# The 64 sample rows of an eight-core hybrid-decoder kernel: branches woven into the first prompt block's period, dense part run beside the last prompt block's

**Trace summary.** How to read it: one execution, slowest core, us unless ns; L and a number is a source line. 1 busy time by engine, 2 the same in 40 slices (tenths; PEclk the granted TensorE clock), 3 DMA queues, 4 the chain that set the end, 5 groups by cost and what they waited for, 6 DMA issues and landing times.

```text
span 1874.5 us, 33531 instructions; the slowest of 8 cores (1861.0 to 1874.5 us)
## 1 busy us (share of the span) xinstructions
PE 1499.0 (80%) x13424; PEld 731.4 (39%) x13424; DVE 849.2 (45%) x1517; ACT 737.1 (39%) x1344; POOL 68.1 (4%) x112
## 2 busy tenths in 40 slices
PE   5684778979798889797899697978997854889945
PEld 2323633433354434343444243334442312454432
DVE  1565434356544252656353526483444255443331
ACT  3553434446334343563243426542432234411221
POOL 1000000000000000000000100000001001000000
PEclk9685568979899989798999798989997876899967
DMA  9942025964458444122122442221313846113397
GB/s 201 238 126 58 2 91 107 216 161 135 136 128 202 138 148 163 68 91 90 56 105 102 157 146 102 96 70 68 114 58 110 270 157 176 68 46 135 112 307 243
DMA packets 41605, 243.52 MB, mean 130 GB/s; under 512 B 4720, under 2 KB 5104, under 8 KB 22128
## 3 DMA queue, kind: packets, MB, share of 16 engines
q1 hardware_dynamic: 21024, 138.12, 20.9%
q0 software_dynamic: 15824, 71.80, 17.6%
q10 hardware_dynamic: 4608, 31.46, 5.0%
HBM read 227.49 MB, written 48.44 MB: 147 GB/s over the span
## 4 chain that ended last, share of the span: by engine, by line
PE 61%; DVE 16%; ACT 9%; DMA 8%; issue 6%; SPq 0%; ACTq 0%; DVEq 0%; POOL 0%; POOLq 0%
PE ps L1040 13%; PE ps L1028 10%; PE ps L996 8%; PE ps L604 4%; PE ps L717 4%; DMA sb_yring<-wbf 3%; PE ps L1007 2%; DMA sb_xring<-wbfx 2%; PE ps L805 1%; PE ps L696 1%; PE ps L685 1%; PE ps L793 1%; PE ps L881 1%; DVE sb_arx L1541 1%; PE ps L781 1%
## 5 line engine op out<-in xcount | busy, mean ns | idle before, releaser
L1028 PE MATMUL ps<-sb_hT,sb_yring 128*128 128x512 bf16 (+1 forms) x1280 | 277.0, 371 | 10.6 <-DMA sb_yring<-wbf 7.3
L1040 PE MATMUL ps<-sb_yring,sb_ary 128*128 128x512 bf16 (+1 forms) x1088 | 269.3, 396 | 12.6 <-DMA sb_yring<-wbf 7.7
L1667 DVE TENSOR_TENSOR sb_ary<-sb_ary 128x512 bf16<-128x512 f32 (+1 forms) x160 | 95.2, 596 | 163.4 <-ACT sb_ary L1345 162.5
L1028 PEld LDWEIGHTS ps<-sb_hT,sb_yring 128*128 128x128 bf16 x1280 | 109.7, 106 | 141.3 <-issue 52.5
L1345 ACT ACTIVATE sb_ary<-ps 128x512 f32<-128x512 f32 (+1 forms) x160 | 83.2, 522 | 191.2 <-PE ps L1028 190.1
L996 PE MATMUL ps<-sb_hT,sb_yring 128*128 128x512 bf16 (+1 forms) x640 | 140.8, 369 | 20.8 <-DMA sb_yring<-wbf 10.2
L1040 PEld LDWEIGHTS ps<-sb_yring,sb_ary 128*128 128x128 bf16 (+1 forms) x1088 | 102.7, 101 | 136.3 <-issue 38.5
L1642 DVE SCALAR_TENSOR_TENSOR sb_ary<-sb_ary,ps 128x512 f32<-128x512 f32 (+1 forms) x80 | 47.5, 594 | 218.6 <-PE ps L996 190.4
L1674 DVE TENSOR_TENSOR sb_ary<-sb_ary,ps 128x512 f32<-128x512 f32 (+1 forms) x68 | 46.7, 687 | 151.2 <-PE ps L1040 151.1
L717 PE MATMUL ps<-sb_hT,sb_xring 128*128 128x512 bf16 (+1 forms) x448 | 92.0, 363 | 19.0 <-DVE sb_arx L1471 10.5
L604 PE MATMUL ps<-sb_hT,sb_xring 128*128 128x512 bf16 (+1 forms) x448 | 89.5, 348 | 16.6 <-DMA sh_s<-sb_arx 5.6
(11 more groups left out here) (277 smaller groups left out, 2313.3 us busy)
## 6 DMA issues: line engine op xcount, KB each, us to landing
sb_yring<-wbf SPq DMA_DIRECT2D x72, 1024.0 KB, 5.5
sb_xring<-wbfx ACTq DMA_DIRECT2D x28, 1024.0 KB, 6.1
sb_yring<-wbf SPq DMA_DIRECT2D x32, 768.0 KB, 6.0
sb_yring<-wy POOLq DMA_DIRECT2D x18, 1024.0 KB, 11.7
wbf<-sb_yring SPq DMA_DIRECT2D x18, 1024.0 KB, 5.5
sb_ary<-xp POOLq DMA_DIRECT2D x16, 512.0 KB, 7.4
y_p<-sb_ary POOLq DMA_DIRECT2D x16, 512.0 KB, 4.8
sb_yring<-wy POOLq DMA_DIRECT2D x8, 768.0 KB, 9.5
```

The lines of the kernel that those rows point to most:

```text
L1028: m = e.matmul(p, wu[:, k, (fb % 4) * 128:(fb % 4 + 1) * 128], h[:, k, 0:n], start=k == 0, stop=k == 7)
L1040: m = e.matmul(p, Y.aT[:, k, i * 128:i * 128 + r], wd[k // 8][:, k % 8, :], start=k == 0, stop=k == 15)
L1667: e.tensor_tensor(Y.aT[:, s % 16, 0:n], rl, rl, ALU.mult)._wait_ge(*on("rl", b, s)).then_inc(*inc("aT", b, s))
```

**Starting point.**

| | before |
|---|---|
| median of 3 runs (lowest to highest), us | 1879.09 (1878.85 to 1883.09) |
| the profiled execution's own time, us | 1876.18 |
| its span (slowest core), us | 1874.5 |
| spans of the 8 cores, us | 1861.0 to 1874.5 |
| mean granted TensorE clock, by core | 0.856 to 0.863 |
| busy: PE, DVE, ACT | 80%, 45%, 39% |
| chain that ended last: PE, DVE, ACT, DMA, issue | 61%, 16%, 9%, 8%, 6% |
| moved between device memory and the core | 243.52 MB |

**Computes.**

```
h = RMSNorm(x);  u = h @ W_in            # 1024 -> 5888 columns: HGRN2 | RWKV-7 | gates
o_a, S_a = hgrn2(u_a, S_a)               # 4 heads, state 128x128, chunks of 64 rows
o_b, S_b = rwkv7(u_b, h_prev, S_b)       # 8 heads, state 64x64, delta rule, chunks of 64 rows
x = x + (sigmoid(g_a) * (o_a @ W_a) + sigmoid(g_b) * (o_b @ W_b)) @ W_out
x = x + relu(RMSNorm(x) @ W_up)^2 @ W_down          # 1024 -> 4096 -> 1024
y = RMSNorm(x)
# returned: y, S_a, S_b and the last h of each sequence, for the prompt and for the samples
```

**Change tried.** The samples are no longer a period of their own. Their branch part is issued in period 0 with that of group 0: norms and projections in alternation (`together`), then a step of the sample HGRN2 states for every fourth step of the prompt's, then the sample's h1 and recurrence beside the prompt's recurrence at 0.8 steps for each (`beside`); what is left of the second sequence when the first has ended is issued after it. The sample branch gets PSUM banks 5 to 7, its own small transposed tiles, and buffers in memory that is idle in period 0: the dense arena, the dense weight slots and the second transposed block. So the first four dense weight pieces, which were loaded at the start, are now loaded as those slots come free. The sample's four h1 weight pieces are read a second time, as bf16. The dense part of the samples is issued in alternation with that of group 3, on the same weight pieces, in the branch's former banks and arena; its tile steps come in the fourth of four steps. After group 3's branch no branch runs any more. Loads and stores of the HGRN2 sample states, and loads and stores of the RWKV-7 ones, move from GpSimd's queue to SyncE's.

```diff
-NBLK = 5
+NBLK = 4
...
+Banks = collections.namedtuple("Banks", "x kt su att ms rb n2 pd pa rn bs var gate lag")
+PROMPT_BANKS = Banks((0, 1), (2, 3), (2, 3), 4, 4, (2, 3), (4, 0), (2, 0), (3, 0), (4, 0), (2, 3), 4, (2, 3), 2)
+SAMPLE_BANKS = Banks((5, 6), (7, 7), (6, 7), 6, 6, (7, 7), (7, 192), (7, 0), (7, 64), (7, 128), (6, 6), 7, (6, 6), 1)
...
+def beside(main, extra, rate, behind=0):
+    credit = 0.0
+    for k, _ in enumerate(main):
+        if k >= behind:
+            credit += rate
+        while credit >= 1.0:
+            next(extra, None)
+            credit -= 1.0
+    for _ in extra:
+        pass
+HGRN_PROJECTIONS = 17
+STATE_RATE, STATE_BEHIND = 0.25, 10
+RWKV_RATE = 0.8
+def first_period(norm, hgrn, h1, rwkv, a, s):
+    for _ in together(norm(a), norm(s)):
+        pass
+    ha, hs = hgrn(a), hgrn(s)
+    for _ in together(itertools.islice(ha, HGRN_PROJECTIONS), itertools.islice(hs, HGRN_PROJECTIONS)):
+        pass
+    beside(itertools.chain(ha, h1(a)), hs, STATE_RATE, STATE_BEHIND)
+    beside(rwkv(a), itertools.chain(h1(s), rwkv(s)), RWKV_RATE)
...
+        hTs = sb("hTs", [128, 8, 80], BF16)
+        oTs = sb("oTs", [128, 8, 64], BF16)
...
+        YR = [r[:].bitcast(F32) for r in yring]
+        HT1 = hT[1][:].rearrange("p k c -> p (k c)").bitcast(F32)
...
+            A = Arena(ary, 3072)
+            B.s0b, B.vbd, B.csts = v16(A.bf(2048)), v16(A.bf(2048)), A.bf(2048)
+            B.s0f = [v16(YR[0]), v16(YR[1])]
...
+        def sample_rwkv_buffers(n):
+            B, A = SimpleBuffers(), Arena(ary, 2048)
+            B.at, B.rt, B.bt, B.kt, B.pT, B.vT = (v4(A.bf(4 * n)) for _ in range(6))
+            B.twa, B.sgd = A.bf(n), A.bf(n)
...
+            A = Arena(HT1, 2048)
+            B.tile = [tile_buffers(A)]
+            B.R = heads(A.bf(512))
+            A = Arena(ary, 4096, 2048)
+            B.Xb, B.Ub = heads(A.bf(512)), heads(A.bf(512))
+            B.LM = [pairs_of(A.bf(1024)) for _ in range(2)]
+            B.G_tm = A.f32(512)
+            A = Arena(ary, 8192, 4096)
+            B.s0n = [v16(A.f32(1024)) for _ in range(4)]
+            A = Arena(ary, YA, 8192)
+            B.esel, B.GtT = A.f32(1024), v4(A.f32(256))
+            A = Arena(YR[0], 2048)
+            B.hsb = [A.bf(2048).rearrange("p (b k) -> p b k", b=16) for _ in range(2)]
+            A = Arena(YR[1], 2048)
+            B.s0c, B.atm = (v16(A.bf(1024)) for _ in range(2))
+            B.bdb, B.bdk = B.s0c, B.atm
+            B.csts = A.bf(2048)
+            return B
...
+        YS.small, YS.banks = (24, 25, 26, 27), (0, 1, 2)
...
+            if b == 0 and p < 3:
+                b = SAMPLE
...
+            if b == NBLK - 1:
+                b = SAMPLE
...
+        x_order = [(SAMPLE, p) for p in range(4, NX)] + [(b, p) for b in range(1, NBLK) for p in range(NX)]
...
+            b = min(b, NBLK - 1)
             return on(f"{'yring' if b else 'ycast'}{(b * NY + p) % YSLOTS}", b, p)
...
+            for p in (2, 3):
+                sp_keep_x(e, p)
+            sp_hgrn_state_in(e, 0)
+            sp_hgrn_state_in(e, 1)
+            for p in (0, 1, 4, 5, 6, 7):
+                sp_keep_x(e, p)
+            for j in range(4):
+                e.wait_ge(*on("hst_dve.s0", j))
+                e.dma_start(out=hg_s[:, j, :, :].rearrange("b k v -> k b v"), in_=HB[SAMPLE].s0f[j % 2]).then_inc(*land(f"o_hgs{j % 2}", *([j] if j < 2 else [])))
+                if j < 2:
+                    sp_hgrn_state_in(e, j + 2)
+            for p in (4, 5):
+                name, *key = x_done(0, p)
+                e.wait_ge(*on(name, *key))
+                e.wait_ge(*on(f"kept{p}"))
+            for q in range(4):
+                e.dma_start(out=RB[SAMPLE].s0n[q], in_=swk[:, 2 * q:2 * q + 2, :, :].rearrange("b h i k -> (h i) b k")).then_inc(*land(f"s0n{q}"))
+            after_hgrn(e, GR[SAMPLE])
+            e.dma_start(out=RB[SAMPLE].esel[0:64, :], in_=esel_d).then_inc(*land("esel"))
+            for p in (2, 3):
+                sp_keep_y(e, p)
+            for q in range(4):
+                e.wait_ge(*on("states_dve.wk", q, 1))
+                e.dma_start(out=wk_s[:, 2 * q:2 * q + 2, :, :].rearrange("b h i k -> (h i) b k"), in_=RB[SAMPLE].s0n[q]).then_inc(*land(f"o_wks{q}"))
+            for p in (0, 1, *range(YSLOTS, NY)):
+                sp_keep_y(e, p)
             for n in range(NY, NBLK * NY):
...
+            for b in range(NBLK):
+                if b:
                     pool_res_in(e, GR[b - 1])
+                if b == 1:
+                    for p in range(YSLOTS, NY):
+                        pool_y_cast(e, p)
+                if b == 3:
+                    e.wait_ge(*on("hf", 15))
+                    e.dma_start(out=sh_p, in_=N.hf[127:128, :]).then_inc(*land("o_shp"))
+                if b == 0:
+                    e.wait_ge(*on("v_mm", 0, 3))
+                    e.wait_ge(*on("kept3"))
+                    e.dma_start(out=HB[SAMPLE].csts, in_=csts_d).then_inc(*land("csts_h"))
+                    pool_y_cast(e, 2)
+                    pool_y_cast(e, 3)
+                    after_hgrn(e, GR[SAMPLE])
+                    e.dma_start(out=RB[SAMPLE].csts, in_=csts_d).then_inc(*land("csts_r"))
+                    pool_y_cast(e, 0)
+                if b + 1 < NBLK:
+                    pool_norm_in(e, GR[b + 1])
+                if b == 0:
+                    pool_y_cast(e, 1)
                 if b:
                     pool_y_out(e, GR[b - 1])
+            e.wait_ge(*on("Sh", 31))
+            e.dma_start(out=hg_p.rearrange("h k v -> k h v"), in_=Sh[:]).then_inc(*land("o_hgp"))
+            e.wait_ge(*on("wkp_sb"))
+            e.dma_start(out=wk_p.rearrange("h i k -> i h k"), in_=RB[0].ysq[0][0:64, :].rearrange("p (h k) -> p h k", h=8)).then_inc(*land("o_wkp"))
+            pool_res_in(e, GR[NBLK - 1])
+            e.wait_ge(*on("oTb", NBLK - 1, 3))
+            e.dma_start(out=YS.xres[0:64, 0, :], in_=xs).then_inc(*land("xres_s", SAMPLE))
+            pool_y_out(e, GR[NBLK - 1])
+            pool_y_out(e, GR[SAMPLE])
...
+                e.wait_ge(*(on("states_pe.wk_q", 7) if p else on("states_pe.xa", 3)))
...
+                return M.banks[k % 3]
+            if g.is_s:
+                e.wait_ge(*on("oTb", NBLK - 1, 3))
+                e.wait_ge(*on("wkp_sb"))
+            elif b == 0:
+                e.wait_ge(*on("oTb", SAMPLE, 3))
+            else:
                 e.wait_ge(*on("xr5", b - 1, 1, 1, len(GR[b - 1].tiles) - 1))
             e.wait_ge(*on("oTa", b, 3))
             e.wait_ge(*on("oTb", b, 3))
...
+        tile_steps = lambda g: (None, None, None, 0) if g.is_s else range(4)
...
         def pe(e):
             for name in ("cst", "zero"):
                 e.wait_ge(*on(name))
-            for b in range(NBLK + 1):
-                run_period(pe_branch(e, GR[b]) if b < NBLK else (), pe_dense(e, GR[b - 1]) if b else iter(()))
+            first_period(*(functools.partial(f, e) for f in (pe_norm, pe_hgrn, pe_h1, pe_rwkv)), GR[0], GR[SAMPLE])
+            for b in range(1, NBLK):
+                run_period(pe_branch(e, GR[b]), pe_dense(e, GR[b - 1]))
+            for _ in together(pe_dense(e, GR[NBLK - 1]), pe_dense(e, GR[SAMPLE])):
+                pass
...
+            if b == 0:
+                for q in range(4):
+                    e.wait_ge(*on(f"o_wks{q}"))
```

More of the change, by code:

```diff
@@ L2 @@
 import contextlib
+import functools
 import itertools
@@ L290, in hgrn_buffers @@
             B.lg = two(A.f32, n)
-            B.v_tm, B.kt_tm = [A.bf(512) for _ in range(ntile)], [A.bf(512) for _ in range(ntile)]
+            B.v_tm, B.kt_tm = four(A.bf, 512), four(A.bf, 512)
             B.att = [v4(A.bf(512)) for _ in range(2)]
@@ L298, in hgrn_buffers @@
             A = Arena(arx, XA, start)
[L299 to L302, removed]
-            return B
[L305 to L323, removed]
+            B.sq = four(A.f32, 512)
@@ new lines, in hgrn_buffers, with sample_norm_buffers, sample_hgrn_buffers @@
+            return B
+        YR = [r[:].bitcast(F32) for r in yring]
+        HT1 = hT[1][:].rearrange("p k c -> p (k c)").bitcast(F32)
+        def sample_norm_buffers():
+            B = SimpleBuffers()
+            A = Arena(YR[0], 2048)
+            B.xin = two(A.f32, 1024)
+            A = Arena(YR[1], 2048)
+            B.hb = two(A.bf, 1024)
+            B.hf = A.f32(1024)
+            return B
+        NS = sample_norm_buffers()
+        def sample_hgrn_buffers(n):
+            B, A = SimpleBuffers(), Arena(HT1, 2048)
+            B.qtT, B.ktT = v4(A.bf(4 * n)), v4(A.bf(4 * n))
+            B.tf = v4(A.f32(4 * n))
+            B.qs, B.gs = four(A.f32, n), four(A.f32, n)
+            B.lg = two(A.f32, n)
+            B.v_tm, B.kt_tm = [A.bf(512)], [A.bf(512)]
+            B.o = v4(A.f32(4 * n))
+            A = Arena(ary, YA, 8192)
+            B.att = [v4(A.bf(512))]
+            B.rs8, B.sq = A.f32(256), [A.f32(256)]
+            B.Ei, B.kf = two(A.f32, n), two(A.f32, n)
+            A = Arena(ary, 3072)
```

(185 more changed lines are left out.)

455 lines of the change are left out of this document (213 added, 242 removed).

**Predicted.** Period 0's recurrence was taken as a chain of latencies, the end as one dense stage bounded by PE alone. 1879 - 202 (end) + 95 (sample branch in period 0) + 5 (late weights) = 1777 us, range 1730 to 1825 us.

**Outcome.** Faster: a run takes 3.8% less time than it did.

The change made the kernel faster: the ratio to the kernel before is 0.9616, with an interval from 0.9588 to 0.9643, so 1879.99 us become about 1808 us (the median over all four runs is 1809.84 us, lowest 1804.87, highest 1835.48).

What follows compares the result with a forecast made beforehand.

Steps and rivals of the forecast that it cites:

- The end of the kernel: From about 1432 us to the end: 442 us become one dense stage bounded by PE alone, 240 us, taking off about 202.
- The first stretch of period 0: HGRN2 and projections before the prompt's recurrence: the woven sample branch adds 30 us there, with 5 for the rest.
- The recurrence of period 0: Prompt's recurrence, 141 to 282 us before: the sample branch woven into idle PE there adds 60 us.
- That the weave would hide part of the branch: Period 0: up to 99 us of sample branch PE work hides only in part, as in-order queues wait for hops.
- Late weight pieces in period 1: Period 1: the dense weight pieces that now load late cost about 5 us.
- The way to the other side: Weave stalls, sample branch costs all 278 us in period 0, period 1 casts late: about 1955 us; slower had chance 0.03.

**Why the prediction was right in direction and 31 us too low.**

The forecast was 1777 us with a range from 1730 to 1825; about 1808 us were measured. The change is faster because the end of the kernel lost far more than the start gained. From the end of the prompt's last branch to the end of the kernel 440.2 us became 241.5, 198.7 less; period 0 grew from 287.6 to 414.8 us, 127.2 more; periods 1 to 3 stayed at 1147 us. Of the 31 us, 32 are growth of period 0 that the forecast lacked and 3 are saving that did not come; 5 us put on period 1 were not needed.

**The end of the kernel (said: 442 us become 240, 202 less; measured: 440.2 become 241.5).** Right, and for the reason given: what is left is one dense stage that PE bounds, busy 206.97 of 241.5 us. That the forecast's 166 + 40 us of PE work meets this busy time to 1 us is luck. Its 40 us for the sample's dense part were some 9 too many, as from stretches at full clock this part adds about 31 us; transposes for the norm (about 5 us busy) and stretches below full clock (0.74 and 0.72 over 8 us each, at the starts of two steps) filled the difference. The saving has two parts, split by a run. With the sample's dense part issued alone behind the prompt's and fetching its own weights, this stretch took 289.4 us: so 47.9 us of the 198.7 come from running the two side by side on the same weight pieces. The other 150.8 come from the sample branch leaving: before, 342.0 us (1434.3 to 1776.3) went by with that branch woven into the last prompt block's dense part; without the branch that dense part takes 185.6 us. (The sample's own part took 98.2 us before and 103.8 in that run.)

**The first stretch of period 0 (said: 30 for HGRN2 and projections, 5 for the rest; measured 44.8).** Too low by 10. PE busy time rose by 21.7 us and DVE's by 29.8 in it, and PE idle time rose by another 23. Two new delays are of that size together: PE starts its projections 7 us later (34.0 us against 27.0), now behind both norms, and at the sample's HGRN2 states it waits 15.1 us for ScalarE's casts of the loaded states. The weave does little there: with the sample's HGRN2 states and recurrence all issued behind the prompt's, this stretch is only 7 us longer.

**The recurrence of period 0 (said 60; measured 82.4).** This is the term that was most mis-sized. The sample branch's PE work was bounded from above at 99 us for the whole branch, and the growth of period 0 was put at 95 us, on the thought that the weave would hide the branch in part. The bound held: PE busy time rose by 89.0 us in period 0, 67.3 of them here (158.50 - 91.18). What failed is the hiding: PE idle time did not fall but rose too, here from 40.9 to 56.0 us, by 38 in the whole of period 0. Three things are seen in the rows. First, the granted clock in this stretch is 0.54 before and 0.53 after, so that one record of the state-decay matmuls (64x64, f32, which lay out the decays of the sample's states) costs 100 ns where it cost 50 in period 4. Second, PE time added there is paid in full: with the 128 decay matmuls issued twice, PE busy time rose by 26.5 us and the stretch by 27.4. That is shown for this one line, which stands in a chain between PE and DVE. Taking work away gives less back: with these matmuls in bf16 19.4 us of their PE time went and the stretch fell by 13.0 us, to a kernel of about 1795 us. Third, the sample's states have fewer PSUM banks here, and the two halves of each group of decays share one: PE waits 7.6 us in front of them for DVE, which it did not before. What a second bank would give back was not tried.

**That the weave would hide part of the branch.** Right as such. With no weave at all in period 0 the recurrence stretch is 270.7 us instead of 214.5 and the kernel takes about 1871 us. The weave is thus worth about 63 us, and without it the change would have brought 9 us and not 72. What it hides are mostly the sample's hops, its waits for another engine's result: of the 56.2 us by which the stretch is shorter, 43.3 are PE idle time and 12.9 PE busy time.

**Late weight pieces in period 1 (said 5 us; measured 0.3, and 0.8 on the mean of the cores).** The pieces that load late arrive in time: none of PE's longer waits from 414.8 to 900 us is for one.

**The way to the other side (a branch that costs all of the 278 us it spanned, 1955 us).** It did not happen: even unwoven, the branch costs 478.1 - 287.6 = 190.5 us in period 0, less than the 278 us it spanned between dense matmuls.

What is not settled is how much the half clock costs in total. That one line doubles is shown. For the size of the rest there is an estimate: added up over its lines, the matmuls of the sample's h1 and recurrence are busy some 61 us before, among dense matmuls at a mean clock of 0.82, and some 94 us when they run alone behind the prompt's at 0.50, 33 us more. These sums count overlapping records twice, and how much of the 33 us the kernel would get back was not tried.

The Trainium skill bears on this: "TensorE: Matmul & The Clock Gate", section "What's actually happening", says that the engine's default clock is the gated one, 1.2 GHz, and that activity releases it to 2.4 GHz. The two levels are what the rows show (0.50 and 1.00). But being busy, as the profile counts it, did not release the clock here: in the run with doubled decays PE was busy for 16.90 of 16.90 us, mostly with 64x64 matmuls, at a granted 0.50. The measurement decides.

**What to carry to other kernels.**

When latency-bound work is moved beside other latency-bound work, start from its full PE time at the clock that holds where it goes, plus some idle time; mostly the hops between engines hide, and here 127 us were paid for 89 us of added PE busy time. Look also at what the moved work must now share, as here a PSUM bank. When a small group needs the same streamed weights as a large one, issue it on the same pieces: here it then cost about 31 us of PE time, by an estimate from rows, and in a run with a weight pass of its own the kernel's end was 47.9 us longer. A shift test is worth making: if the stretches that were not touched keep their length, as the middle of this kernel did (1143.0 us before and 1143.8 after on the mean of the cores), the whole outcome can be booked to the stretches that were touched. Take the mean of the cores for it, as single cores differ by 12 us.

**What the hardware showed that was not expected.**

- Through the recurrence of period 0, where most matmuls are 64x64, the clock stayed at or near 0.50 however busy PE was. It is 0.54 with PE busy 69% of the time (91.18 of 132.10 us), 0.53 at 74% (158.50 of 214.50), 0.54 at 76% (185.02 of 241.90), and 0.50 over 16.9 us without a gap. In the last stretch, mostly matmuls of 512 columns, it is 0.92 at 86%. What decides between the two is not shown: in the run without the weave, PE is busy, mostly with 512-column matmuls, for 7.00 of 7.00 us from 331 us on, at a clock of 0.50.
- 128 matmuls of 64x64 are busy 26.2 us in f32 and 6.8 us in bf16 at the same clock of 0.50, a factor of 3.9. The Trainium skill, "FP8 and Floating Point Precision", section "TensorE Precision Notes", gives four passes for true f32; the trace agrees.
